# Sixteen gate-and-up pairs of a SwiGLU as seven half-size products each, with the sums spread over transfers, PSUM and VectorE

### What is the reference?

```python
def swiglu(x, w_gate, w_up, w_down):
    return (jax.nn.silu(x @ w_gate) * (x @ w_up)) @ w_down
...
        x = x + FFN_RESIDUAL_SCALE * swiglu(rms_norm(x, ffn1_norm[l]), ffn1_w_gate[l], ffn1_w_up[l], ffn1_w_down[l])
        x = x + hybrid_mixer(rms_norm(x, mix_norm[l]), w_in[l], conv_w[l], conv_b[l], dt_bias[l], a_log[l],
                             d_skip[l], ssm_norm[l], w_branch_ssm[l], w_branch_attn[l], w_out[l])
        x = x + FFN_RESIDUAL_SCALE * swiglu(rms_norm(x, ffn2_norm[l]), ffn2_w_gate[l], ffn2_w_up[l], ffn2_w_down[l])
    return rms_norm(x, final_norm)
```

### What does the change do?

The first six pairs stay as they are. For the hidden tiles 6 to 21 the gate and up panels are taken as a 2x2 block matrix (gate or up, by first or second half of the 1024 inputs), and the normed activations as another (halves of the inputs, by halves of the 512 tokens). Their product is made by seven block products (a Winograd form of Strassen's) in place of eight. A block product is four 128x128 blocks by 256 tokens, with three fp32r products at each block. Four sums of weight blocks are needed for each pair: two (`S1`, `S3` of the form, operands 2 and 5) are made by GpSimd for pairs 6 and 7, and after that by two plain and two adding transfers from HBM; the other two (operands 3 and 4) are made by VectorE into PSUM banks. The four sums of activation blocks are made once by GpSimd. The seven products are combined by VectorE from PSUM into `gate_s` and `up_s`. The norm's factor is applied to the activations (`yn`) beforehand. Hidden tiles are kept in float32 and split into `hH` and `hL` by ScalarE and VectorE, all of them from the last pair on, since the room of `hH` and `hL` is used for other things until then.

```diff
 HALO = 3
 NEAR = OWN + HALO
...
+PAIR0 = 6
+HALF = T // 2
...
 STEPS += [("down1", j) for j in range(3 * KD)] + steps_of(MIXER_ON)
 SMALL = {"sum", "rt", "turn", "wi", "cs", "score", "xtr", "btr", "csq", "cb", "state", "y", "gss", "logit", "ptr", "pv",
          "sturn", "oturn", "uturn", "dturn"}
...
+PAIR_ORDER = []
+for _f in range(PAIR0, KF):
+    _behind = [(7, _f - 1), (4, _f - 1)] if _f > PAIR0 else []
+    if _f < KF - 1:
+        PAIR_ORDER += [(1, _f), (2, _f)] + _behind[:1] + [(5, _f), (6, _f)] + _behind[1:] + [(3, _f)]
+    else:
+        PAIR_ORDER += [(1, _f), (2, _f)] + _behind[:1] + [(5, _f), (6, _f), (3, _f)] + _behind[1:] + [(7, _f), (4, _f)]
+PAIR_COUNT = {p: n + 1 for n, p in enumerate(PAIR_ORDER)}
+OPERAND_OF = {1: 0, 2: 1, 5: 2, 6: 3, 3: 4, 7: 5, 4: 6}
...
+OPERANDS, SPARE = 13, 5
+FILL = [0, 1, 2, 5, 3, 6, 4]
...
+USED_BEFORE = {w: PAIR_ORDER[n - OPERANDS] if n >= OPERANDS else None for n, w in enumerate(_filled)}
...
+READ_ORDER = [(what, _f - behind) for _f in range(PAIR0, KF - 1) for what, behind in (
...
+PAIR_BANKS, SUM_BANKS = (0, 1, 4, 5, 6, 2), (3, 7)
+NORMAL = {4: range(KD // 2), 5: range(KD // 2, KD)}
+T_STAGES = {6: [("t", 1), ("t", 2)], 7: [("t", 3), ("t", 5)], 8: [("t", 6), ("t", 7)], 9: [(PAIR0, 0), (PAIR0, 1), ("t", 4)],
+            10: [(PAIR0, 2), (PAIR0, 3), (PAIR0, 4)], 11: [(PAIR0, 6), (PAIR0, 5)]}
+SUMS = 10
+DMA0 = PAIR0 + 2
...
+LOW_ORDER = HIGH_ORDER + [(_f, k) for _f in range(PAIR0 + 1, KF) for k in LOW_MADE]
...
+        gate_s, gate_a, up_s = sb("gate_s", [T]), sb("gate_a", [T]), sb("up_s", [T])
+        first, u2, u3, cross = [sb(n, [HALF]) for n in ("first", "u2", "u3", "cross")]
+        place[0] = hL_at
+        hid = sb("hid", [KF, T])
+        place[0] = hL_at + PAIR0 * 4 * T
...
+            if p[-1] == "pair":
+                if kind == 1:
+                    return [(copied, k - PAIR0 + 1)]
+                return [(pair_read, READ_COUNT[({2: "c11", 3: "c12", 4: "c21", 5: "cross", 6: "u2", 7: "c22"}[kind], k)])]
...
+        def sum_of(k):
+            return bank[SUM_BANKS[k - 3]][:, 0:UNIT]
...
...
+                eng.wait_ge(pair_done, PAIR_COUNT[before])
+            elif q >= SPARE:
+                eng.wait_ge(panel_done, 2 * PAIR0 - SPLITS + (split_place(q)[0] + 1) % SPLITS + 1)
+            elif q < SPARE - 1:
+                eng.wait_ge(pool_sums, 4)
+                eng.wait_ge(op_lo, LOW_COUNT[("t", 3)])
+        def wait_sums(eng, f, k):
+            if f < DMA0:
+                eng.wait_ge(pool_sums, 4 + 2 * (f - PAIR0) + (1 if k == 2 else 2))
+            else:
+                eng.wait_ge(sums_made, 32 * (f - DMA0 + 1))
...
         def tiled(ap, w_=OWN):
             return ap.rearrange("p (j q) -> p j q", q=w_)
...
+            def sums_13(f):
+                wait_raw(pool, f, 0)
+                wait_raw(pool, f, 1)
+                gate, up = raw_of(f, 0), raw_of(f, 1)
+                wait_operand(pool, f, 2)
+                gp.tensor_tensor(opF[operand(f, 2)][:], up[:, 0:UNIT], up[:, UNIT:], ALU.add).then_inc(pool_sums, 1)
+                wait_operand(pool, f, 5)
+                gp.tensor_tensor(opF[operand(f, 5)][:], gate[:, 0:UNIT], up[:, 0:UNIT], ALU.add).then_inc(pool_sums, 1)
+            def begin_sums(f):
+                wait_operand(pool, f, 2)
+                gp.dma_start(opF[operand(f, 2)][:], w[PANEL[("up1", 2 * f + 1)], :, 0:UNIT]).then_inc(sums_begun, 16)
+                wait_operand(pool, f, 5)
+                gp.dma_start(opF[operand(f, 5)][:], w[PANEL[("up1", 2 * f)], :, 0:UNIT]).then_inc(sums_begun, 16)
+            def end_sums(f):
+                pool.wait_ge(sums_begun, 32 * (f - DMA0 + 1))
+                gp.dma_start(opF[operand(f, 2)][:], w[PANEL[("up1", 2 * f + 1)], :, UNIT:2 * UNIT], accum_op=ALU.add)                    .then_inc(sums_made, 16)
+                gp.dma_start(opF[operand(f, 5)][:], w[PANEL[("up1", 2 * f + 1)], :, 0:UNIT], accum_op=ALU.add)                    .then_inc(sums_made, 16)
+            def pair_hidden(f):
+                pool.wait_ge(silu_done, f + 1)
+                pool.wait_ge(pair_read, READ_COUNT[("c21", f)])
+                gp.tensor_tensor(hid[:, f], gate_a[:], up_s[:], ALU.mult).then_inc(hid_done, 1)
...
                     pool.wait_ge(silu_done, f + 1)
                     pool.wait_ge(up_ready, f + 1)
-                    pool.wait_ge(hlo_done, f)
-                    gp.tensor_tensor(hid[:], gate_a[:], up_s[:], ALU.mult).then_inc(hid_done, 1)
-                    pool.wait_ge(hid_done, f + 1)
-                    pool.wait_ge(hhi_done, f + 1)
-                    gp.tensor_tensor(hL[:, f], hid[:], hH[:, f].bitcast(F32), ALU.subtract).then_inc(hlo_done, 1)
...
+                if step == ("up1", 9):
+                    sums_13(PAIR0)
+                if kind == "pair":
+                    f = step[1]
+                    if f + 1 < DMA0:
+                        sums_13(f + 1)
+                    if DMA0 <= f + 2 < KF:
+                        begin_sums(f + 2)
+                        end_sums(f + 2)
+                    if f > PAIR0:
+                        pair_hidden(f - 1)
...
+                A(hH[:, f], hid[:, f], ACT.Copy).then_inc(hhi_done, 1)
+            def high_operand(f, k):
+                q = operand(f, k)
+                if k in (0, 1, 6):
+                    wait_raw(act, f, k == 6)
+                    wait_operand(act, f, k)
+                    src = raw_of(f, k == 6)[:, UNIT:] if k else raw_of(f, 0)[:, 0:UNIT]
+                elif k in (2, 5):
+                    wait_sums(act, f, k)
+                    src = opF[q][:]
+                else:
+                    act.wait_ge(s24_done, 2 * (f - PAIR0) + 2)
+                    wait_operand(act, f, k)
+                    src = sum_of(k)
+                A(opH[q][:], src, ACT.Copy).then_inc(op_hi, 1)
+            def copy_first(f):
+                act.wait_ge(pair_done, PAIR_COUNT[(1, f)])
+                if f > PAIR0:
+                    act.wait_ge(pair_read, READ_COUNT[("u2", f - 1)])
+                A(first[:], region_of(1, f), ACT.Copy).then_inc(copied, 1)
+            def silu_pair(f):
+                act.wait_ge(pair_read, READ_COUNT[("c12", f)])
+                act.wait_ge(pair_read, READ_COUNT[("c11", f)])
+                act.wait_ge(hid_done, f)
+                A(gate_a[:], gate_s[:], ACT.Silu).then_inc(silu_done, 1)
+            def high_t(m):
+                if m < 4:
+                    act.wait_ge(pair_read, KD)
+                    A(tH[m][:], y_block(yn, m), ACT.Copy).then_inc(op_hi, 1)
+                else:
+                    act.wait_ge(pool_sums, {5: 1, 6: 2, 4: 3, 7: 4}[m])
+                    A(tH[m][:], tF[m][:], ACT.Copy).then_inc(op_hi, 1)
             def warm(function):
...
+                elif kind == "pair":
+                    f = step[1]
+                    if f < PAIRS_LAST:
+                        high_operand(f + 1, 0)
+                        high_operand(f + 1, 1)
+                        if f > PAIR0:
+                            silu_pair(f - 1)
+                        copy_first(f)
+                        high_operand(f + 1, 2)
+                        high_operand(f + 1, 5)
+                        high_operand(f + 1, 3)
+                        high_operand(f + 1, 6)
+                        high_operand(f + 1, 4)
+                    else:
+                        silu_pair(f - 1)
+                        copy_first(f)
+                        high_hidden(0)
+                        high_hidden(1)
+                        split_hi(2 * KF + 1)
+                        for b in range(2, 9):
+                            high_hidden(b)
+                        split_hi(2 * KF + 2)
+                elif kind == "down1" and step[1] < 3:
+                    if step[1] == 0:
+                        for b in range(9, 12):
+                            high_hidden(b)
+                        silu_pair(PAIRS_LAST)
+                        for b in range(12, 15):
+                            high_hidden(b)
+                        split_hi(2 * KF + 3)
+                        for b in range(15, KF - 1):
+                            high_hidden(b)
+                    elif step[1] == 1:
...
                         continue
...
@@ -991,6 +1267,84 @@
...
+            def low_hidden(f):
+                dve.wait_ge(hhi_done, f + 1)
+                V.tensor_tensor(hL[:, f], hid[:, f], hH[:, f].bitcast(F32), ALU.subtract).then_inc(hlo_done, 1)
+            def low_operand(f, k):
+                q = operand(f, k)
+                dve.wait_ge(op_hi, HIGH_COUNT[(f, k)])
+                if k in (0, 1, 6):
+                    src = raw_of(f, k == 6)[:, UNIT:] if k else raw_of(f, 0)[:, 0:UNIT]
+                else:
+                    src = opF[q][:] if k in (2, 5) else sum_of(k)
+                V.tensor_tensor(opL[q][:], src, opH[q][:].bitcast(F32), ALU.subtract).then_inc(op_lo, 1)
+            def sums_24(f):
```

(225 more changed lines are left out.)

93 lines of the change are left out of this document (70 added, 23 removed).

### What did one profiled run look like?

One profiled execution on the slowest core, in us unless ns is written; L12 is line 12 of the kernel. 1 busy time (PEld: TensorE's weight loads), 2 busy tenths in 40 slices (PEclk: granted clock), 3 DMA queues, 4 the chain that ended last, 5 costly groups with the idle time before them and its releaser, 6 DMA issues.

```text
span 753.4 us, 9856 instructions; the slowest of 8 cores (745.9 to 753.4 us)
## 1 busy us (share of the span) xinstructions
PE 732.0 (97%) x3943; PEld 552.2 (73%) x3943; DVE 344.7 (46%) x497; ACT 267.7 (36%) x372; POOL 107.5 (14%) x133
## 2 busy tenths in 40 slices
PE   8999999999999999999999999999999998988987
PEld 6788888888888888888888677767677766554654
DVE  3843433333333333233338688788764745121001
ACT  4633232232232232223223344638866643111002
POOL 2034122122122110000006000203021010100000
PEclk9999999999999999999999999999999999798999
DMA  8424322322322323232259462855807498999993
GB/s 237 154 84 119 112 84 84 112 84 84 112 84 77 105 78 101 102 99 80 91 178 331 158 205 72 293 167 161 305 39 224 173 336 280 316 340 326 330 336 120
DMA packets 36093, 127.55 MB, mean 169 GB/s; under 512 B 4224, under 2 KB 4544, under 8 KB 36048
## 3 DMA queue, kind: packets, MB, share of 16 engines
q1 hardware_dynamic: 35712, 126.80, 50.9%
q0 software_dynamic: 192, 0.11, 0.1%
q10 hardware_dynamic: 144, 0.02, 0.0%
HBM read 126.64 MB, written 0.26 MB: 168 GB/s over the span
## 4 chain that ended last, share of the span: by engine, by line
PE 94%; DVE 2%; DMA 2%; ACT 1%; issue 1%; SPq 0%; DVEq 0%; ACTq 0%
PE bank L1346 22%; PE bank L1348 22%; PE bank L1347 22%; PE bank L1370 17%; PE bank L1530 2%; DMA xT<-xT_in 2%; PE bank L1553 1%; PE bank L1512 1%; PE bank L1454 1%; PE bank L1359 1%; PE bank L1507 1%; PE bank L1360 1%; PE bank L1361 1%; PE bank L1558 1%; PE bank L1522 1%
## 5 line engine op out<-in xcount | busy, mean ns | idle before, releaser
L1346 PE MATMUL bank<-aH,wH 128*128 128x512 f32 x520 | 208.1, 400 | 0.0
L1348 PE MATMUL bank<-aH,wL 128*128 128x512 f32 x520 | 206.1, 396 | 0.0
L1347 PE MATMUL bank<-aL,wH 128*128 128x512 f32 x520 | 206.1, 396 | 0.0
L978 DVE TENSOR_TENSOR wL<-raw,wH 128x1024 fp32r<-128x1024 f32 (+3 forms) x92 | 118.4, 1293 | 157.9 <-ACT wH L722 157.0
L1346 PEld LDWEIGHTS bank<-aH,wH 128*128 128x128 f32 x520 | 97.9, 188 | 25.8 <-issue 2.7
L1348 PEld LDWEIGHTS bank<-aH,wL 128*128 128x128 f32 x520 | 97.9, 188 | 23.8
L1347 PEld LDWEIGHTS bank<-aL,wH 128*128 128x128 f32 x520 | 98.0, 188 | 23.3 <-issue 0.2
L722 ACT ACTIVATE wH<-raw 128x1024 fp32r<-128x1024 f32 (+3 forms) x92 | 93.4, 1023 | 55.5 <-PE bank L1348 53.1
L1370 PE MATMUL bank<-raw,aS 128*64 128x256 f32 x704 | 84.0, 390 | 4.9 <-DVE gsil L1305 4.5
L1370 PEld LDWEIGHTS bank<-raw,aS 128*64 128x64 f32 x704 | 50.1, 139 | 34.4 <-DVE gsil L1305 6.2
L1347 PE MATMUL bank<-hL,wH 128*128 128x512 f32 x176 | 69.8, 396 | 0.0
(11 more groups left out here) (256 smaller groups left out, 718.6 us busy)
## 6 DMA issues: line engine op xcount, KB each, us to landing
raw<-w SPq DMA_DIRECT2D x219, 512.0 KB, 7.6
raw<-w SPq DMA_DIRECT2D x16, 448.0 KB, 3.1
xT<-xT_in SPq DMA_DIRECT2D x4, 512.0 KB, 9.7
raw<-w SPq DMA_DIRECT2D x4, 256.0 KB, 7.5
raw<-w SPq DMA_DIRECT2D x2, 444.0 KB, 3.2
raw<-w SPq DMA_DIRECT2D x1, 296.0 KB, 2.5
outT<-xsk SPq DMA_DIRECT2D x2, 128.0 KB, 1.8
convc<-convc POOLq DMA_DIRECT2D x1, 60.0 KB, 3.0
```

The lines of the kernel that those rows point to most:

```text
L978: V.tensor_tensor(wL[SPLIT_OF[p]][:, 0:WIDTH[p]], raw[SLOT_OF[p]][:, 0:WIDTH[p]], wH[SPLIT_OF[p]][:, 0:WIDTH[p]].bitcast(F32), ALU.subtrac ...
L1346: mm(out, h, rh(b), start=first and b == 0, stop=False)
L1347: mm(out, h, rl_(b), start=False, stop=False)
L1348: ins = mm(out, l, rh(b), start=False, stop=last and b == blocks - 1)
```

### What were the times without the change?

| | before |
|---|---|
| median of 3 runs | 752.73 us (752.72 to 755.51) |
| the profiled execution's own time | 755.29 us |
| its span (slowest core, core 4) | 753.4 us |
| spans of the 8 cores | 745.9 to 753.4 us |
| TensorE busy | 732.0 us (97%) |
| TensorE weight loads busy | 552.2 us (73%) |
| VectorE busy | 344.7 us (46%) |
| ScalarE busy | 267.7 us (36%) |
| GpSimd busy | 107.5 us (14%) |
| TensorE on the chain that ended last | 94% of the span |

### What happened to the run time?

Slower: a run takes 3.2% more time than it did.

The kernel after takes 779.7 us (median of 5 runs) against 752.7 us before. In two of the five runs (843 and 849 us) one die was at a lower clock throughout; without them the median is 777.0 us and the ratio 1.032, with a 95% interval of 1.028 to 1.036. The change makes the kernel 24 to 27 us slower; 743 us was forecast.

What follows compares the result with a forecast made beforehand. The prediction took VectorE, not TensorE, to set each pair at about 10.4 us against 11.2, saving 0.8 × 16 = 13 us, with about 3 us given back: 752.7 − 13 + 3 = 743 us, range 734 to 758.

Steps and rivals of the forecast that it cites:

- TensorE's pace: Sixteen pairs of up panels: 84 products of 256 columns at about 0.119 us, 10.0 us a pair against 11.2 before.
- VectorE as the bound: In the pairs, VectorE, not TensorE, sets the pair: 9.1 us of work, about 10.4 us with gaps.
- the term of the gaps: VectorE's in-order queue: 21 waits a pair with 0.06 us of gap at each, taking 9.1 us to about 10.4.
- GpSimd (1.3 us of product and the adding transfers) has room: In the pairs, GpSimd, with 1.3 us of product and the adding transfers, was claimed to have room, as ScalarE (about 5.5 us).
- The strongest way to the other side: Waits on ScalarE and two chained adding transfers stall VectorE 2 us a pair: 12 us pairs, about 766 us; slower 0.20.
- Filling and ending: Filling the first pair and splitting 22 hidden tiles at the end (15 us of VectorE) gives back about 3 us.

### Why was the prediction wrong, and where it was right?

**Main cause of the outcome.** Two of the four weight sums of each pair were made by two transfers in a row into the same buffer, the second adding to the first. The chain of buffer free, plain transfer landed, adding transfer landed, sums on VectorE, reads of PSUM behind them in VectorE's queue was longer than a pair may be: a pair took 12.7 us in place of 11.2 us before. The length of a pair goes with the length of this chain (from the issue of the first plain transfer to VectorE's sum, median of fourteen):

| | chain | pair | kernel |
|---|---|---|---|
| adding transfers left out, part of the computation with them | 6.8 us | 9.9 us | 736.5 us |
| the kernel as changed | 13.0 us | 12.7 us | 777.0 to 779.7 us, run again 780.2 us |
| adding transfers issued later, behind GpSimd's product | 18.5 us | 15.0 us | 815.7 us |
| no such transfers, the sums made by GpSimd, nothing left out | none | 10.3 us | 743.7 us |

So the transfers cost 34 to 36 us against the sums on GpSimd, and turn a gain of 11 us (743.7 against 754.3 for the kernel before on the same chip) into a loss of 24 to 27 us.

**TensorE's pace: right.** The prediction took 0.119 us for a product of 256 columns, on the slope from products of 512 and 296 columns. With the same arithmetic as before but products of 256 columns it was 0.118 us, and the same in the seven products when nothing held them up (9.9 us a pair, 10.0 foreseen).

**VectorE as the bound: wrong, by the term of the gaps.** The prediction put VectorE's work at 9.1 us a pair and added 21 gaps of 0.06 us, for which it had no row, to reach 10.4 us, more than TensorE's 10.0. The work was about right: VectorE was busy for 8.7 us a pair in the kernel as changed (91.6 × 84/880) and for 8.8 us with the adding transfers left out, where TensorE, not VectorE, set the pair at 9.9 us. The gaps were not there: where VectorE had work ready, subtractions that last 0.68 us started 0.60 us apart, as here on core 4 of the kernel as changed, with GpSimd idle:

```profile
147.59 0.68 DVE L1282 TENSOR_TENSOR opL<-raw,opH 128x512 fp32r<-128x512 f32 x1
...
148.19 0.68 DVE L1282 TENSOR_TENSOR opL<-bank,opH 128x512 fp32r<-128x512 f32 x1
...
148.79 0.68 DVE L1282 TENSOR_TENSOR opL<-opF,opH 128x512 fp32r<-128x512 f32 x1
```

With the sums on GpSimd the pair did take 10.3 us with VectorE full, but by another cause: its subtractions ran longer beside GpSimd's sums (the last section), which made its work 10.2 us. That this variant's 743.7 us is next to the forecast of 743 us is in part luck.

**The step that failed: "GpSimd (1.3 us of product and the adding transfers) has room".** It priced an engine's busy time, where the cost was a latency in an in-order queue. GpSimd was indeed busy for only 45.8 of 133 us. But it waited 34.8 us for plain transfers to land before it could issue the adding ones, the second of these landed 6.3 us after its issue in the median (up to 8.6), and the queues of ScalarE and VectorE stood behind them: ScalarE waited 24.2 us for them and 36.3 us for the product that GpSimd had queued behind its wait, VectorE 19.6 us for them and 21.0 us for ScalarE. The rows before showed no adding transfer and none issued by GpSimd of this size, so that this term had no duration at all in the sum; it should have been written as a chain, with the free time of the buffer at its head and VectorE's first need at its end.

**The strongest way to the other side: the right mechanism, too small and too unlikely.** It named waits on ScalarE and on the two chained adding transfers that stall VectorE for 2 us a pair, and gave a pair of 12 us and 766 us. With its own terms, 10.4 + 2 is 12.4 us, which over 16 pairs and with the 3 us of filling comes to 775 us. Measured were 12.7 us a pair and 777.0 to 779.7 us. In 133 us, or 10.5 pairs, VectorE waited 19.6 us for the transfers and 21.0 us for ScalarE: 3.9 us a pair, on top of 8.7 us of work. So the stall was twice as long as named, and the work beneath it 1.7 us shorter. A chance of 0.2 was too low for something that hung on the one term without a row.

**Filling and ending, about 3 us: about right.** With the adding transfers left out, `down1` starts at 240.2 us and its last reader of `hH` at 365.2 us, 125.0 us against 123.0 us before; with the sums on GpSimd 126.9 us. That is 2 to 4 us given back. The whole kernel agrees: sixteen pairs of 9.9 us save 21 us, and 736.5 us is 18 us below the 754.5 us of the kernel before on the same chip.

**The clock, not in the prediction, was not the cause.** In the first profile six of eight cores show a mean granted clock of 0.81 to 0.83 in 90 to 280 us and two show 0.91 and 0.92. These two started `down1` at 277.2 and 278.3 us, the six at 275.5 to 282.8 us. Run again, no core had 0.81, and the kernel took 780.2 us. The dips to half clock (1.2 GHz) came behind TensorE's own waits (run again, on core 5, TensorE stood still for 6.6 us up to 160.5 us, and the clock fell to 0.50 within that wait and was back at 1.00 at 165 us); they are a part of the loss, not its start. The Trainium skill, "TensorE: Matmul & The Clock Gate", section "Seeing it yourself", tells of a peak-current limiter that takes a die to 13/16 of the clock under dense products on three or more cores. The level of 0.81 agrees. That it takes the whole die does not (cores 2 and 3 had it, cores 0 and 1 of the same die did not), nor that it always comes: products of 256 columns on eight cores ran at 1.00 for the whole stretch of 133 us. What brought it on in the one profile stays open.

### What carries over to other kernels?

Work handed to transfers is priced by latency, not by bytes: write down the chain from the moment its buffer is free to the moment its reader wants it, one landing for each transfer that has to wait for the one before, and set it against one period of the loop. Where the chain doesn't fit, either give it another period of buffers (not tried here) or make the sum where the data lie; here GpSimd did it with 4.9 us of work a pair in all (63.4 of 133 us busy). And don't ease one engine's wait by putting another wait in front of the longest chain: moving GpSimd's product ahead of the adding transfers made the kernel about 36 us slower still.

### What did the runs show of the hardware that I had not expected?

VectorE's subtraction of two operands in SBUF (128x512) took 0.68 us alone and far longer beside a sum on GpSimd. From the timeline of core 0 with the sums on GpSimd:

```profile
155.73 0.68 DVE L1282 TENSOR_TENSOR opL<-bank,opH 128x512 fp32r<-128x512 f32 x1
...
157.76 3.15 DVE L1282 TENSOR_TENSOR opL<-raw,opH 128x512 fp32r<-128x512 f32 x2
```

```profile
156.91 1.75 POOL L777 TENSOR_TENSOR opF<-raw 128x512 f32<-128x512 f32 x1
158.62 1.74 POOL L779 TENSOR_TENSOR opF<-raw,raw 128x512 f32<-128x512 f32 x1
```

Two subtractions took 3.15 us, where two alone take about 1.3 us (0.68 us each, the second started 0.60 us behind the first), while those with one operand in PSUM stayed at 0.68 us (mean of the 26 in the stretch: 679 ns; of the 39 that read `raw`: 1301 ns). The Trainium skill says in "SBUF — State Buffer", section "Who interferes with whom", that a VectorE instruction with two SBUF inputs contends with a GpSimd instruction that reads SBUF, and one with a single SBUF input does not; the trace agrees. It fits what is left between the two fast variants: 743.7 us with the sums on GpSimd and VectorE full, 736.5 us with the adding transfers left out and VectorE busy for 117.8 of 133 us.

Of the two transfers of 256 KB that add, the first took 4.7 us in the median from issue to landing (3.8 to 6.7) and the second 6.3 us (5.5 to 8.6); the two plain ones in the same kernel took 4.0 and 3.6 us. The first plain one, L784 in the kernel with the adding ones left out, took:

```profile
DMA to landing us min/median/max: 2.9/3.1/4.5
```

The second plain one took 4.8 us there (3.0 to 6.3).
